# Storing the transposed activations with pairs of feature blocks innermost in a hybrid attention layer on eight cores

## What was changed

xT changes from [128, 8, tokens] to [128, 4, tokens, 2]: feature blocks 2a and 2a+1 of one token are neighbours. A window of 512 tokens is then, on each partition, four runs of 1024 elements in place of eight runs of 512, and scr_x has the same order. Every reader of xT steps by two elements where it stepped by one: the moving operand of q, k and the gates, and the weights of v (at steps of 2, 8 and 32 elements). The copy from PSUM writes each of its eight blocks at a step of two elements. The halo's xTh keeps its order.

```diff
-    scr_x = nc.dram_tensor("scr_x", [NW, 128, 8, 512], BF16).ap()
+    scr_x = nc.dram_tensor("scr_x", [NW, 128, 4, 1024], BF16).ap()
...
-    xT = sb("xT", [128, 8, SBT], BF16)
+    xT = sb("xT", [128, 4, SBT, 2], BF16)
...
+    def x_toks(u, k, off, n, step=1):
+        toks = slice(off, off + step * (n - 1) + 1, step)
+        return xTh[:, k, toks] if u.x == "h" else xT[:, k // 2, toks, k % 2]
+
+    def x_block(u):
+        toks = slice(128 * u.b, 128 * u.b + 128)
+        if u.x == "h":
+            return xTh[:, :, toks]
+        return xT[:, :, toks, :].rearrange("p a t b -> p a b t")
+
+    def x_window(w):
+        return xT[:, :, 512 * w:512 * w + 512, :].rearrange("p a t b -> p a (t b)")
...
-                    ins = pe.matmul(bank[:, 128 * i:128 * i + 128], lhsT=x_of(u)[:, k, off:off + step * 127 + 1:step], rhs=wt[:, k, :], start=(k == 0), stop=(k == 7))
+                    ins = pe.matmul(bank[:, 128 * i:128 * i + 128], lhsT=x_toks(u, k, off, 128, step), rhs=wt[:, k, :], start=(k == 0), stop=(k == 7))
...
-                rhs = xsT[:, n, :] if u.kind == "sproj" else x_of(u)[:, n, u.c0:u.c0 + u.ncols]
+                rhs = xsT[:, n, :] if u.kind == "sproj" else x_toks(u, n, u.c0, u.ncols)
...
-                ins = pe.matmul(PS[u.bank][:, :], lhsT=WG[u.j][:, n, :], rhs=xT[:, n, 512 * u.w:512 * u.w + 512], start=(n == 0), stop=(n == 7))
+                ins = pe.matmul(PS[u.bank][:, :], lhsT=WG[u.j][:, n, :], rhs=xT[:, n // 2, 512 * u.w:512 * u.w + 512, n % 2], start=(n == 0), stop=(n == 7))
...
-                dve.tensor_copy(out=x_of(u)[:, :, 128 * u.b:128 * u.b + 128], in_=pbf.rearrange("p (k t) -> p k t", t=128)).then_inc(s_xput, 1)
+                pbf = pbf.rearrange("p (k t) -> p k t", t=128) if u.x == "h" else pbf.rearrange("p (a b t) -> p a b t", a=4, b=2)
+                dve.tensor_copy(out=x_block(u), in_=pbf).then_inc(s_xput, 1)
...
-                pool.dma_start(out=scr_x[u.dst], in_=xT[:, :, 512 * w:512 * w + 512]).then_inc(d_scrx[w], 16)
+                pool.dma_start(out=scr_x[u.dst], in_=x_window(w)).then_inc(d_scrx[w], 16)
...
-                sp.dma_start(out=xT[:, :, 512 * u.w:512 * u.w + 512], in_=scr_x[u.gw]).then_inc(d_xt[u.w], 16)
+                sp.dma_start(out=x_window(u.w), in_=scr_x[u.gw]).then_inc(d_xt[u.w], 16)
```

More of the change, by code:

```diff
@@ L1112, in grp @@
         return fin if fin.h == 1 else fin.mate
-    def x_of(u):
-        return xTh if u.x == "h" else xT
+    def x_toks(u, k, off, n, step=1):
[8 more added lines that the diff above has]
+        return xT[:, :, 512 * w:512 * w + 512, :].rearrange("p a t b -> p a (t b)")
     def psum_free(q, old):
```

## The computation

```
h = rms_norm(x, gain)
parts = split(h @ w_in)        # q, k, v of three dilated groups and of the window mixer, z_A, z_B, g_A, g_B
for g, (window, dil) in enumerate([(128, 1), (512, 4), (2048, 16)]):
    o[g], lse[g] = banded attention over positions t - j*dil, j = 0..window/dil   # per-head norm of q and k, ALiBi
o_a = sum over g of softmax(lse)[g] * o[g]
o_b = sliding window attention, 8 query heads on 2 kv heads, a sink in every denominator
mixed = sigmoid(g_A) * ((o_a * silu(z_A)) @ P_A) + sigmoid(g_B) * ((o_b * silu(z_B)) @ P_B)
y = x + mixed @ w_out
# also returned: the normalised keys and the values of the last window of each group,
# and the same caches for the sampled tokens, shifted by one row
```

## The kernel as it stood

| | |
|---|---|
| time, median of 3 runs | 2184.35 us (2183.07 to 2189.69) |
| the profiled execution's own time | 2194.63 us |
| its span (slowest core, core 1) | 2193.0 us |
| mean granted TensorE clock of that core | 0.927 |
| TensorE busy with matmuls | 1757.0 us (80%) |
| VectorE busy | 1297.8 us (59%) |
| ScalarE busy | 1184.3 us (54%) |
| GpSimd busy | 495.5 us (23%) |
| SyncE's DMA queue (q1) | 97024 packets, 119.95 MB, 20.2% of 16 engines |
| ScalarE's DMA queue (q10) | 5680 packets, 178.06 MB, 36.9% |
| GpSimd's DMA queue (q0) | 30208 packets, 86.82 MB, 19.0% |

### Its profile

One profiled execution on the slowest core, in us unless ns is written; L12 is line 12 of the kernel. 1 busy time (PEld: TensorE's weight loads), 2 busy tenths in 40 slices (PEclk: granted clock), 3 DMA queues, 4 the chain that ended last, 5 costly groups with the idle time before them and its releaser, 6 DMA issues.

```text
span 2193.0 us, 44429 instructions; the slowest of 8 cores (2179.7 to 2193.0 us)
## 1 busy us (share of the span) xinstructions
PE 1757.0 (80%) x14352; PEld 1082.0 (49%) x14352; DVE 1297.8 (59%) x2014; ACT 1184.3 (54%) x2190; POOL 495.5 (23%) x579
## 2 busy tenths in 40 slices
PE   3676776895798986988769886774877999999997
PEld 1454454563565654665446664442443445444443
DVE  3454355564456562655526665785885677777763
ACT  3544465684576872877638785884987111111110
POOL 1032202313204141131411322331223011111101
PEclk8798878898899997999979998998998999999999
DMA  7498755499776996979957698799586488887766
GB/s 181 131 214 231 130 157 146 133 186 175 169 177 160 196 194 147 193 171 182 160 162 201 169 179 193 161 170 169 161 171 149 140 212 219 230 222 194 198 169 169
DMA packets 133135, 387.67 MB, mean 177 GB/s; under 512 B 15392, under 2 KB 87600, under 8 KB 128656
## 3 DMA queue, kind: packets, MB, share of 16 engines
q10 hardware_dynamic: 5680, 178.06, 36.9%
q1 hardware_dynamic: 97024, 119.95, 20.2%
q0 software_dynamic: 30208, 86.82, 19.0%
HBM read 360.08 MB, written 230.06 MB: 269 GB/s over the span
## 4 chain that ended last, share of the span: by engine, by line
PE 53%; ACT 12%; issue 11%; DMA 9%; DVE 9%; another core or an unknown queue 3%; ACTq 1%; POOL 1%; SPq 1%; DVEq 0%; POOLq 0%
PE ps L1165 17%; PE ps L1277 9%; PE ps L1162 7%; PE ps L1296 4%; PE ps L1309 4%; DMA rw<-win 4%; PE ps L1224 4%; PE ps L1204 3%; ACT expt L1431 2%; DMA xT<-scr_x 2%; PE ps L1176 2%; DVE pt L1610 2%; ACT nl L1412 2%; ACT nl L1416 2%
## 5 line engine op out<-in xcount | busy, mean ns | idle before, releaser
L1165 PE MATMUL ps<-xT,rw 128*128 128x512 bf16 x2368 | 626.0, 399 | 77.6 <-DMA xT<-scr_x 49.7
L1610 DVE TENSOR_TENSOR pt<-expt,mask 128x512 bf16<-128x512 f32 x512 | 392.4, 783 | 246.8 <-ACT expt L1431 234.7
L1165 PEld LDWEIGHTS ps<-xT,rw 128*128 128x128 bf16 x2368 | 232.4, 103 | 319.7 <-issue 127.1
L1431 ACT ACTIVATE expt<-ps 128x512 f32<-128x512 f32 x512 | 297.0, 603 | 55.0 <-PE ps L1204 45.2
L1383 ACT ACTIVATE sq<-ps 128x512 bf16<-128x512 f32 x257 | 151.6, 590 | 226.1 <-PE ps L1165 225.1
L1412 ACT ACTIVATE nl<-ps,epsS 128x512 f32<-128x512 f32 x257 | 176.3, 686 | 169.2 <-PE ps L1176 166.0
L1162 PE MATMUL ps<-rw,xT 128*128 128x128 bf16 x3328 | 224.6, 226 | 28.6 <-DMA rw<-win 14.3
L1162 PEld LDWEIGHTS ps<-rw,xT 128*128 128x128 bf16 x3328 | 212.1, 121 | 38.7 <-issue 32.2
L1224 PE MATMUL ps<-pt,rd 128*128 128x128 bf16 (+1 forms) x1280 | 179.8, 269 | 48.6 <-DVE tt L1623 28.6
L1826 POOL COPY ra<-sq 64x512 bf16<-64x512 bf16 x64 | 65.4, 1022 | 623.6 <-DVE sq L1570 498.4
L1204 PE MATMUL ps<-ra,rd 128*128 128x128 bf16 (+1 forms) x1280 | 152.3, 235 | 22.1 <-ACT expt L1431 9.7
(11 more groups left out here) (174 smaller groups left out, 2568.0 us busy)
## 6 DMA issues: line engine op xcount, KB each, us to landing
xT<-scr_x SPq DMA_DIRECT2D x40, 1024.0 KB, 16.5
sa<-ca ACTq DMA_DIRECT2D x32, 1020.0 KB, 11.1
ra<-ca POOLq DMA_DIRECT2D x48, 512.0 KB, 8.8
rw<-win POOLq DMA_DIRECT2D x72, 256.0 KB, 19.7
rb<-x SPq DMA_DIRECT2D x32, 512.0 KB, 6.9
rb<-xh SPq DMA_DIRECT2D x16, 512.0 KB, 8.5
scr_x<-xT POOLq DMA_DIRECT2D x8, 1024.0 KB, 9.3
scr_ab<-ra SPq DMA_DIRECT2D x64, 128.0 KB, 6.9
```

Of the source, the lines that this page charges most:

```text
L1165: ins = pe.matmul(bank[:, 0:u.ncols], lhsT=wt[:, n, :], rhs=rhs, start=(n == 0), stop=(n == 7))
L1431: act.activation(out=EXPT[u.t % 3][:, :], in_=PS[3 + u.st][:, :], func=AF.Exp, scale=0.125).then_inc(s_exp, 1)
L1610: dve.tensor_tensor(out=PT[u.t % 4][:, :].rearrange("p (a c) -> p a c", c=256), in0=EXPT[u.t % 3][:, :].rearrange("p (a c) -> p a c", c=25 ...
```

## A guess before measuring

TensorE was taken to set the time, for short stretches the DMA engines. Gains and costs of 20 - 5 - 3 - 1 = 11 us took 2184 to 2173 us, with 2150 to 2200 us as the range.

## Timing with the edit

Run time went up by 1.2%.

The changed kernel took 2213.26 us (median of 4 runs, 2207.25 to 2311.09) where the kernel before took 2187.02 us in the same comparison. The ratio is 1.0117, with a 95% interval of 1.0063 to 1.017: it is slower, by about 26 us. The ratio leaves out one slow execution of four on each side (2311.09 and 2290.61 us); in that of the changed kernel the cores of one die had a granted clock of 0.82 to 0.83, the others 0.93.

A forecast was written before the change was run, and what follows sets the result against it.

The forecast's parts named there:

- the step of the moving operand: Projections and gates: a moving operand at a step of two elements streams as before, 379 ns for 512 columns.
- the gain from the longer pieces: TensorE's waits for xT: 40% off 49.7 us, about 20 us, with 5 us given back to other waits.
- the strongest counter-case: Moving operand loses 36 ns in each of 2368 matmuls: about 2258 us; chance of slower 0.21.
- nearly always busy in most of the span: TensorE sets the time where the change acts: 99.75 us busy of 100 at 1800 us.
- half as many pieces land in clearly less time: xT loads sharing engines with the cache copies' long pieces take turns piece by piece, so halved pieces land clearly sooner.
- The copy from PSUM doubled as feared: 32 copies of 681 ns may double: VectorE works 22 us more in the first 400 us, 3 us on the path.
- The weight loads of v: 3328 loads get wider steps but hide behind matmuls at about 62 ns each; counted at 1 us.

## Looking back

### Why the prediction was wrong

It forecast a faster kernel, 2173 us with 2150 to 2200 us as the range; measured were 2213 us, 1.2% slower than before. Two steps failed: the step of the moving operand was counted at nothing, and the gain from the longer pieces at 15 us. The loss stood in it as the strongest counter-case, with the right cause and a size too large.

**The main cause: the moving operand was taken to stream as before.** This step failed. At a step of two elements a matmul of 512 columns shows 387 ns in place of 379, and one starts 227 ns after the other in place of 216. With this step put into the kernel before and nothing else changed, it was 1.0047 times as slow (1.0008 to 1.0085), and 10.3 us longer in the mean of the cores. With the moving operand alone made dense again in the changed kernel, the ratio fell to 1.0014 (0.9978 to 1.005), while the whole change stood at 1.0117 and, on another chip, 1.0097. The cost is seen where TensorE hardly waits: the last stage, with 1024 of these matmuls, takes 495 us in place of 485.

The Trainium skill, "Advanced Engine Details and Errata", section "SBUF Cachelines", states that SBUF accesses run at full performance where they hit the same 16-byte line again. A step of two bf16 elements still hits each line four times, so by that rule the operand would have been free. The trace shows 11 ns more from one matmul to the next, and the measurement decides.

**The counter-case was sized as if every matmul lay on the path.** The forecast named a slower moving operand as the strongest way to be wrong, and charged 36 ns to 2368 matmuls, 85 us. The surcharge is 11 ns, 26 us for the 2368 matmuls of the projections, and there most of it disappears. Two kernels on one chip, both with the new transfers and the dense copy, show it: with the changed steps of the moving operand and of v's weights TensorE was busy for 1289.4 us ahead of the last stage, with the steps of before for 1263.4, but idle for 362.6 against 386.7 (means of the cores whose traces are complete), and the last stage began only 2 us later. The 1024 matmuls of the merge gates were left out of that count, and they are the ones that cost. The forecast had taken TensorE to be nearly always busy in most of the span, from a stretch at 1800 us; that holds for the last stage, but in the 1663 us ahead of it TensorE was idle for 383.

**The gain from the transfers was mis-sized: 20 us less waiting, 15 net.** With the transfers alone changed, the ratio was 0.9977 (0.9946 to 1.0008), the core mean 2.9 us shorter with an error of 1.9, and the waits for xT were 50.5 us in the mean of the cores, against 52.1. The step that failed is that half as many pieces land in clearly less time. SyncE's queue went from 97024 to 76544 packets, and its share of the DMA engines only from 20.2% to 19.6%. The loads that TensorE waited for took 49.2 and 50.0 us from issue to landing, on average, in the two kernels with 1 KB pieces, and 44.0 to 47.2 us in the six with 2 KB pieces: 2 to 6 us less. (The longest loads of all, 62 to 67 us in the changed kernel, start at about 1450 us, and TensorE does not wait for them.) The waits for xT in the changed kernel are shorter (43.7 us) for another reason as well: with 1 KB pieces and only the matmuls slowed they were already 47.7 us. This term was 12 us too high, which is as much of the forecast's miss as the moving operand makes; but the transfers slow nothing down.

**The copy from PSUM doubled as feared, and its price is too small to see.** It went from 681 to 1292 ns, 20 us more of VectorE in the first 400 us. Made dense again alone, it left the kernel at 1.006 (1.0022 to 1.0098); and among kernels with a dense moving operand, those with and without the slow copy stood at 1.0014 and 1.0019. A few us, as the 3 us foreseen, can't be told from none. The Trainium skill, "Advanced Engine Details and Errata", section "Mode Summary", gives VectorE two elements a cycle for 16-bit data at a unit stride. The trace agrees: the output's innermost step is all that differs, and the time is 1.9 times as long.

**The weight loads of v were said to hide, at 1 us.** Most do: 96 matmuls at a token step of 16 take 6.26 us where they took 6.17. Those at a token step of 4 don't quite: 32 take 2.12 us in place of 1.95, 5.4 us for the 32 units. The term was about 6 us of TensorE's time, not 1, and how much of it reached the kernel's time is not shown. It was read off the runs at a step of 16, which already had the long loads (147 ns) before the change; the runs that changed most were the others.

**What stays open.** In the mean of the cores, the moving operand's step alone cost 10.3 us (error 2.7) and all the rest of the change together 1.2 us (error 2.0). The whole change cost 19.1 us (error 3.0) on the chip where it was repeated, and 16.6 us without one execution at a lower clock. Whether the step costs more in the changed kernel than in the one before, or the rest is noise, isn't settled. Nor are the 26 us of the first comparison: between its two traces the slowest core got 12.6 us longer and the mean of the cores 3.8 us, and the kernel before was traced in an execution (2194.63 us) longer than the three that the ratio uses (2183.07 to 2189.69 us).

One thing may add to it. In 6 of the 32 core traces of kernels with the stepped operand, in three executions of four, the last stage took 498.7 to 506.7 us, and in none of the 32 with a dense one was it over 486.0 us. The four longest of the six (502.6 to 506.7 us) had a granted clock of 0.81 to 0.87 near the end. In the two executions of the whole change that were traced, the slowest core was not one of them. Two cores of the changed kernel from 2100 to 2150 us (busy of TensorE, weight loads, VectorE, ScalarE, GpSimd, then the clock), core 2 and then core 4:

```profile
2100.00:2150.00 50.00, 50.00 (x279) 21.87 (x277) 26.02 (x60) 6.39 (x12) 3.24 (x6) 0.83 0.33 107
```

```profile
2100.00:2150.00 50.00, 49.76 (x316) 23.00 (x315) 29.78 (x67) 8.37 (x17) 4.35 (x8) 1.00 0.39 121
```

TensorE is busy throughout in both, yet core 2 gets 279 matmuls done and core 4 does 316. Whether the stepped operand causes this was not tried.

### What to carry to other kernels

Before a layout is changed for the DMA engines, count who reads it: here 40 loads got longer pieces, and 3392 matmuls, 3328 weight loads and 32 copies got a wider step. A small surcharge on each matmul costs nothing where TensorE waits anyway and its full price where it doesn't, so price it stage by stage, with the busiest stage first (97% here). Read the surcharge from the distance between starts (11 ns), as the duration of a single matmul shows less of it (8 ns). A wait for a transfer gets shorter only if the transfers waited for do, here by 2 to 6 of 50 us; the median landing says little about it.

### What the runs showed of the hardware

- A bf16 moving operand at a step of two elements: 387 ns for 128x512 in place of 379, and 227 ns in place of 216 from start to start. A stage that hardly waits, with 1024 of them, went from 485.2 to 495.4 us.
- Loads of 128x128 bf16 weights took 95 to 98 ns dense and still 98 ns at a step of 2 elements, 113 ns at 4, 143 to 147 ns at 8, 147 ns at 16 and 150 ns at 32. A wider step shows in the pace of the matmuls too: 32 of them went from 1.95 to 2.12 us as their step went from 4 to 8 elements.
- A VectorE copy of 128x1024 bf16 from PSUM took 681 ns with a dense output and 1292 ns with an output at a step of two elements.
- Pieces of 2 KB in place of 1 KB took 20480 packets off a queue and 0.6 points off its share of the engines. Issuing a store of 1 MB on GpSimd's queue fell from 873 to 732 ns, while its packets stayed at 30208.
